# Masks of two attentions, the order of two output chunks and the gates of single heads, in a three-layer kernel

## The edit

The mask of the latent attention is no longer a matmul: rows 64 and 96 of the rotary operands qr_t and kr_t, which held zeros, now hold the two factors of the mask. The mask of the differential attention covers 256 columns, by a strided view, where it covered 384. The first two chunks of the product with b_w_out take their units in turns, two and two, as those of a_w_out do. The differential heads are gated one by one, at units of their own, and transposed two units later than before (one later for the last pair). The rotation of two heads of the query is one series of 6 operations of VectorE, where it was two series of 6.

```diff
 UNITS = [(c, i) for c in range(NCH) for i in range(len(CHUNKS[c][3]) // 2)]
-n = UNITS.index((C_OUT, 0))
-UNITS[n:n + 16] = [(C_OUT + c, 2 * g + i) for g in range(4) for c in range(2) for i in range(2)]
+for first in (C_OUT, C_OUTB):
+    n = UNITS.index((first, 0))
+    UNITS[n:n + 16] = [(first + c, 2 * g + i) for g in range(4) for c in range(2) for i in range(2)]
 DONE = [max(u for u, (c, _) in enumerate(UNITS) if c == n) + 1 for n in range(NCH)]
 JUST_DONE = {u: c for c, u in enumerate(DONE)}
 FIRST = [next(u for u, (c, _) in enumerate(UNITS) if c == n) for n in range(NCH)] + [len(UNITS)]
...
 MLA_FROM, MLA_STEP = FIRST[C_SBQ] + 3, 5
 SB_FROM, SB_STEP = FIRST[C_MG], 4
-Z2_AT = [FIRST[C_ZB] + at for at in (9, 19, 24, 32)]
-GATE_AT = [FIRST[C_ZB] + at for at in (10, 20, 25, 34)]
-OG_AT = [at + 2 for at in GATE_AT]
-
-QU_AT = [FIRST[C_QUP + 2] + 1, FIRST[C_QUP + 2] + 2, FIRST[C_QUP + 3] + 2, FIRST[C_KVUP] + 1]
+Z2_AT = [FIRST[C_ZB] + at for at in (10, 20, 25, 32)]
+GATE_AT = [FIRST[C_ZB] + at for at in (11, 12, 21, 22, 26, 27, 33, 35)]
+OG_AT = [FIRST[C_ZB] + at for at in (14, 24, 29, 37)]
+
+QU_AT = [FIRST[C_QUP + 3] + at for at in (-1, 0, 2, 3)]
 HG_AT = {"mg": [FIRST[C_MG + 1] + 5, FIRST[C_SG] + 5], "sg": [FIRST[C_SG + 1] + 5, FIRST[C_OUT2] + 4]}
...
 PI_LOW = 3.1415925
...
                 chain.dma_start(pair_products(n, 0), pair_products(n, 1), accum_op=ALU.add)\
                     .then_inc(S[f"pair{n % SUMS}_summed"], 16)
             pool.wait_ge(S["d_scores"], HEADS)
-            chain.memset(qr_t[:, :, :], 0.0).then_inc(S["rope_padded"], 1)
+            chain.memset(qr_t[:, :, :], 0.0).then_inc(S["rope_zero"], 1)
+            pool.wait_ge(S["rope_zero"], 1)
+            chain.memset(kr_t[64:65, 64:P], MASKED)
+            chain.memset(kr_t[96:97, P + 64:SEQ], MASKED)
+            chain.memset(qr_t[64:65, :, 0:64], 1.0)
+            chain.memset(qr_t[96:97, :, P:P + 64], 1.0).then_inc(S["rope_padded"], 1)
         @block.scalar
...
                     if j < 2:
                         transposed(act, f"q{j + 2}")
                     else:
-                        act.wait_ge(S["d_gated"], j - 1)
+                        act.wait_ge(S["d_gated"], 2 * (j - 1))
                     evacuate(C_ZB + j, stage_at(j % 2), ACT.Silu, r_x1)
                     want(EXP_LN)
                 if u in OG_AT:
...
                         if i % 2:
                             ins.then_inc(S["t_hi_ready"], 1)
-                if s == 2 and C_OUTB < c <= C_CQ:
-                    j = c - C_OUTB - 1
+                if C_OUTB <= JUST_DONE.get(u - 2, 0) < C_CQ:
+                    j = JUST_DONE[u - 2] - C_OUTB
                     hi_parts(f"v{j}", "B", 4 * j, "pre_norm_w_2")
                 if u == FIRST[C_CQ] + 2:
                     act.wait_ge(S["x2_ready"], 4)
...
                 if 0 <= h < HEADS and b == 2:
                     refined[h] = note(refine(f"o{h}"))
                 if u in GATE_AT:
-                    j = GATE_AT.index(u)
+                    h = GATE_AT.index(u)
+                    j = h // 2
                     dve.wait_ge(S["chunk_read_act"], acts_up_to(C_ZB + j))
-                    dve.wait_ge(S["dve_chain"], refined[2 * j + 1])
-                    for h in (2 * j, 2 * j + 1):
-                        for tok in range(TT):
-                            a = heads_out[:, h % 4, tok, :]
-                            ins = V.scalar_tensor_tensor(
-                                a, a, root[f"o{h}"]["r"][:, tok:tok + 1],
-                                stage[:, j % 2, tok, 256 * (h % 2):256 * (h % 2) + 256], ALU.mult, ALU.mult)
+                    dve.wait_ge(S["dve_chain"], refined[h])
+                    for tok in range(TT):
+                        a = heads_out[:, h % 4, tok, :]
+                        ins = V.scalar_tensor_tensor(
+                            a, a, root[f"o{h}"]["r"][:, tok:tok + 1],
+                            stage[:, j % 2, tok, 256 * (h % 2):256 * (h % 2) + 256], ALU.mult, ALU.mult)
                     ins.then_inc(S["d_gated"], 1)
                 if u in OG_AT:
                     lo_parts("A", 4 * OG_AT.index(u), lambda i: sub_gain[:, i % 2:i % 2 + 1])
-                if s == 0 and C_OUTB < c <= C_CQ:
-                    add_residual(c - 1, "x2_ready")
-                if s == 2 and C_OUTB < c <= C_CQ:
-                    lo_parts("B", 4 * (c - C_OUTB - 1), gain_of("pre_norm_w_2", 4 * (c - C_OUTB - 1)))
+                if C_OUTB <= JUST_DONE.get(u, 0) < C_CQ:
+                    add_residual(JUST_DONE[u], "x2_ready")
+                if C_OUTB <= JUST_DONE.get(u - 2, 0) < C_CQ:
+                    j = JUST_DONE[u - 2] - C_OUTB
+                    lo_parts("B", 4 * j, gain_of("pre_norm_w_2", 4 * j))
                 if u == FIRST[C_CQ] + 6:
                     variance("x2", 1.0 / D)
                     refine("x2").then_inc(S["x2_scale_ready"], 1)
...
                 if s == 0 and C_QUP < c <= C_KVUP:
                     j = c - C_QUP - 1
                     dve.wait_ge(S["chunk_read_act"], acts_up_to(c - 1))
-                    tmp = [rope[:, i, :, :] for i in (4, 5, 0, 1)]
-                    for h in range(2):
-                        a = qu_stage[:, j % 2, :, h * 192 + DH:h * 192 + DH + ROT].unsqueeze(2)
-                        ins = rotate(a, 1, (tmp[2 * h].unsqueeze(2), tmp[2 * h + 1].unsqueeze(2)))
-                        if h == 0:
-                            note(ins)
-                    ins.then_inc(S["qu_roped"], 1)
+                    if j > 0:
+                        dve.wait_ge(S["qu_roped"], j)
+                    both = qu_stage[:, j % 2, :, :].rearrange("p t (h n) -> p t h n", h=2)[:, :, :, DH:DH + ROT]
+                    rotate(both, 2, [rope[:, i:i + 2, :, :].rearrange("p h t n -> p t h n") for i in (4, 0)])\
+                        .then_inc(S["qu_roped"], 1)
                 for m, c0, k0 in (("mg", C_MG, 8), ("sg", C_SG, 0)):
                     if u in HG_AT[m]:
...
             pieces = [(0, 0, 0), (P, P, 0), (2 * P, P, P)]
-            def masked_scores(banks, operands):
-
-                for bank in banks:
-                    T.matmul(PS[:, bank, 0:3 * P], mask_rows[:, 0:P], mask_rows[:, P:4 * P], start=True, stop=False)
-                for bank, pairs in zip(banks, operands):
-                    for f, q0, k0 in pieces:
-                        for i, (q, k) in enumerate(pairs):
-                            ins = T.matmul(PS[:, bank, f:f + P], q[:, q0:q0 + P], k[:, k0:k0 + P],
-                                           start=False, stop=f == 2 * P and i == len(pairs) - 1)
+            def scores(bank, pairs, begun):
+
+                for f, q0, k0 in pieces:
+                    for i, (q, k) in enumerate(pairs):
+                        ins = T.matmul(PS[:, bank, f:f + P], q[:, q0:q0 + P], k[:, k0:k0 + P],
+                                       start=not begun and f == 0 and i == 0,
+                                       stop=f == 2 * P and i == len(pairs) - 1)
                 return ins
+
+            def masks(bank):
+
+                both = PS[:, bank, 0:3 * P].rearrange("p (b n) -> p b n", n=P)[:, 0:3:2, :]
+                T.matmul(both, mask_rows[:, 0:P],
+                         mask_rows[:, P:4 * P].rearrange("p (b n) -> p b n", n=P)[:, 0:3:2, :],
+                         start=True, stop=False)
             def staged(buf):
                 return lambda tok, i: stage[:, buf, tok, i * P:(i + 1) * P]
...
                         pe.wait_ge(S["t_copied"], COPY_NO[f"q{h // 2}"] + 1)
                         if h:
                             pe.wait_ge(S["on_ready"], h)
-                        masked_scores((6, 7), [[(q_t[:, 2 * h + m, :], k_t[:, 2 * h + m, :])] for m in range(2)])\
+                        masks(6)
+                        masks(7)
+                        scores(6, [(q_t[:, 2 * h, :], k_t[:, 2 * h, :])], begun=True)
+                        scores(7, [(q_t[:, 2 * h + 1, :], k_t[:, 2 * h + 1, :])], begun=True)\
                             .then_inc(S["d_scores"], 1)
                     if b == 3:
                         pe.wait_ge(S["d_probs"], h + 1)
...
                             .then_inc(S["d_out"], 1)
                 if u in OG_AT:
                     j = OG_AT.index(u)
-                    pe.wait_ge(S["d_gated"], j + 1)
+                    pe.wait_ge(S["d_gated"], 2 * (j + 1))
                     transpose_chunk(f"og{j}", lambda tok, i: heads_out[:, (2 * j + i // 2) % 4, tok,
                                                                        (i % 2) * P:(i % 2 + 1) * P])
-                if s == 2 and C_OUTB < c <= C_CQ:
-                    j = c - C_OUTB - 1
+                if C_OUTB <= JUST_DONE.get(u - 2, 0) < C_CQ:
+                    j = JUST_DONE[u - 2] - C_OUTB
                     pe.wait_ge(S["x2_ready"], j + 1)
                     transpose_chunk(f"v{j}", rows(j))
                 if u == FIRST[C_CKV] + 4:
...
```

(4 more changed lines are left out.)

## What the kernel has to compute

```python
def _diff_attention(q, k, v, lam):            # 8 heads, two score maps each, 256 tokens
    ...
        mask = key_chunk[None, :] <= q_chunk[:, None]      # chunks of 64 tokens
        sc = jnp.einsum("bqhmd,bkhmd->bhmqk", q_blk, k, preferred_element_type=jnp.float32)
        p = jax.nn.softmax(jnp.where(mask, sc, -jnp.inf), axis=-1).astype(v.dtype)
        o = jnp.einsum("bhmqk,bkhe->bqhme", p, v)
        return o[:, :, :, 0] - lam * o[:, :, :, 1]

def _diff_layer(x, k, v, norm_g, w_in, q_norm_g, lam_p, subln_g, w_out, layer_idx):
    ...
    o = _rms_norm(o, subln_g) * (1.0 - lam_init)
    o = o.reshape(bsz, s, DIFF_V) * jax.nn.silu(z)         # z: the second half of h @ w_in
    return x + o @ w_out

def hybrid_layer(x, cos, sin, pre_norm_w, w_in, q_norm_w, w_q_up, ...):
    ...
    q_full = (rms_norm(c_q, q_norm_w) @ w_q_up).reshape(b, s, MLA_HEADS, MLA_QK_DIM)
    q_nope, q_rot = jnp.split(q_full, [MLA_NOPE_DIM], axis=-1)       # 128 and 64 wide
    q_rot = apply_rope(q_rot, cos[:, :, None, :], sin[:, :, None, :])
    ...
    k_rot = apply_rope(k_rope, cos, sin)                             # one for all 8 heads
    o_b = from_heads(chunk_causal_softmax_attention(q_mla, k_mla, v_mla.transpose(0, 2, 1, 3)))
```

## Baseline

| | us |
|---|---|
| median of 3 runs | 1298.65 |
| lowest and highest | 1298.42 and 1300.09 |
| the profiled execution, own time | 1300.06 |
| the profiled execution, span | 1298.2 |
| PE busy | 1283.5 (99%) |
| PEld busy (weight loads, beside PE) | 1056.1 (81%) |
| DVE busy | 832.7 (64%) |
| ACT busy | 795.5 (61%) |
| POOL busy | 38.1 (3%) |
| share of PE in the chain that ended last | 89% |
| idle of PE before the mask matmuls, L1416 | 0.5 |
| mean granted TensorE clock | 0.999 of full |

### One profiled run, no edit

How to read it: one execution, slowest core, us unless ns; L and a number is a source line. 1 busy time by engine, 2 the same in 40 slices (tenths; PEclk the granted TensorE clock), 3 DMA queues, 4 the chain that set the end, 5 groups by cost and what they waited for, 6 DMA issues and landing times.

```text
span 1298.2 us, 16244 instructions
## 1 busy us (share of the span) xinstructions
PE 1283.5 (99%) x6015; PEld 1056.1 (81%) x6015; DVE 832.7 (64%) x1283; ACT 795.5 (61%) x1302; POOL 38.1 (3%) x89
## 2 busy tenths in 40 slices
PE   9999999999999999999999999999999999999997
PEld 7877777778888888888888887889888888888886
DVE  5689999988556665446666666555644444566545
ACT  6599999966547554445556665446844444666543
POOL 1011111100000000000000000000000000000000
PEclk9999999999999999999999999999999999999999
DMA  7789999965566656665544445665655556655563
GB/s 264 231 241 271 282 275 285 261 193 176 183 191 182 190 180 194 194 194 184 167 148 153 146 150 176 192 183 160 180 150 153 154 159 186 190 164 157 177 194 133
DMA packets 124935, 248.08 MB, mean 191 GB/s; under 512 B 7837, under 2 KB 12569, under 8 KB 124697
## 3 DMA queue, kind: packets, MB, share of 16 engines
q1 hardware_dynamic: 119496, 227.63, 55.7%
q0 software_dynamic: 5328, 19.40, 7.8%
q10 hardware_dynamic: 32, 0.01, 0.0%
HBM read 225.51 MB, written 2.10 MB: 175 GB/s over the span
## 4 chain that ended last, share of the span: by engine, by line
PE 89%; ACT 5%; DVE 3%; DMA 2%; issue 1%; SPq 0%; DVEq 0%; ACTq 0%
PE PS L1485 26%; PE PS L1487 26%; PE PS L1486 26%; PE PS L1406 3%; ACT w_hi L500 2%; DMA w_raw<-in_a_w_in 2%; PE PS L1420 2%; PE PS L1473 2%; ACT tap_products L926 1%; ACT L481 1%; DVE w_lo L960 1%; DMA tap_products<-tap_products 1%; DVE heads_out L1297 1%; ACT stage L558 0%; ACT work L756 0%
## 5 line engine op out<-in xcount | busy, mean ns | idle before, releaser
L960 DVE TENSOR_TENSOR w_lo<-w_raw,w_hi 128x1024 fp32r<-128x1024 f32 (+2 forms) x413 | 499.0, 1210 | 386.5 <-ACT w_hi L500 384.8
L500 ACT ACTIVATE w_hi<-w_raw 128x1024 fp32r<-128x1024 f32 (+2 forms) x413 | 431.1, 1047 | 386.4 <-PE PS L1487 373.8
L1485 PE MATMUL PS<-w_hi,actA_hi 128*128 128x512 f32 (+1 forms) x884 | 349.1, 395 | 1.4 <-DVE actA_lo L975 1.2
L1487 PE MATMUL PS<-w_hi,actA_lo 128*128 128x512 f32 (+1 forms) x884 | 342.8, 388 | 0.0
L1486 PE MATMUL PS<-w_lo,actA_hi 128*128 128x512 f32 (+1 forms) x884 | 342.3, 387 | 0.0
L1485 PE MATMUL PS<-w_hi,actB_hi 128*128 128x512 f32 (+1 forms) x768 | 305.0, 397 | 0.0
L1487 PE MATMUL PS<-w_hi,actB_lo 128*128 128x512 f32 (+1 forms) x768 | 297.3, 387 | 0.0
L1486 PE MATMUL PS<-w_lo,actB_hi 128*128 128x512 f32 (+1 forms) x768 | 296.5, 386 | 0.0
L1485 PEld LDWEIGHTS PS<-w_hi,actA_hi 128*128 128x128 f32 x884 | 166.0, 188 | 37.5 <-issue 3.3
L1486 PEld LDWEIGHTS PS<-w_lo,actA_hi 128*128 128x128 f32 x884 | 166.1, 188 | 33.8 <-issue 1.9
L1487 PEld LDWEIGHTS PS<-w_hi,actA_lo 128*128 128x128 f32 x884 | 165.9, 188 | 33.9
(11 more groups left out here) (238 smaller groups left out, 781.3 us busy)
## 6 DMA issues: line engine op xcount, KB each, us to landing
w_raw<-in_a_w_in SPq DMA_DIRECT2D x96, 512.0 KB, 6.5
w_raw<-in_w_in SPq DMA_DIRECT2D x88, 512.0 KB, 3.7
w_raw<-in_w_kv SPq DMA_DIRECT2D x64, 512.0 KB, 4.1
w_raw<-in_b_w_in SPq DMA_DIRECT2D x64, 512.0 KB, 3.8
tap_products<-tap_products POOLq DMA_DIRECT2D x37, 512.0 KB, 7.7
w_raw<-in_a_w_out SPq DMA_DIRECT2D x32, 512.0 KB, 3.9
w_raw<-in_b_w_out SPq DMA_DIRECT2D x32, 512.0 KB, 3.8
w_raw<-in_w_out SPq DMA_DIRECT2D x32, 512.0 KB, 4.3
```

Source lines behind the costliest of these rows:

```text
L500: nc.scalar.activation(split_slot(u)[0], w_raw[:, RAW_SLOT[u], 0:2 * w], ACT.Copy)\
L960: V.tensor_tensor(wl, w_raw[:, RAW_SLOT[u], 0:2 * w], wh.bitcast(F32), ALU.subtract)\
L1485: T.matmul(bank, ah, wh[:, kk, :], start=first and kk == 0, stop=False)
L1487: ins = T.matmul(bank, al, wh[:, kk, :], start=False, stop=last and kk == 1)
```

## On the chip

The kernel needs nearly the same time, 0.35% less.

| | before | after |
|---|---|---|
| median, us | 1298.42 (5 runs) | 1294.11 (5 runs) |
| lowest and highest, us | 1298.21 and 1300.09 | 1293.22 and 1295.63 |
| profiled execution: own time, span, us | 1300.06, 1298.2 | 1294.54, 1291.9 |
| PE busy, us | 1283.5 | 1279.8 |
| instructions | 16244 | 16215 |

The ratio is 0.9965, with a 95% interval of 0.995 to 0.9979: 4.3 us less, between 2.7 and 6.5. The time of before is that of the runs made beside after.

The account below looks back on a forecast made before the run. TensorE, busy for 99% of the span, was taken as the bound. Terms 1.4 + 0.6 + 1.8 + 0.8 = 4.6 us off 1298.65 gave 1294.1, with new waits 1294.3 us; range 1292.6 to 1296.9.

Parts of the forecast that it names:

- new waits: Whole kernel: a little time lost to waits that the change adds, taking the forecast from 1294.1 to 1294.3 us.
- The latent masks: Latent attention: eight mask matmuls go, each 0.18 us before the next instruction starts, other products keeping their shape; 1.4 us.
- The narrower differential masks: Differential attention: 256 of 384 mask columns save 0.08 us of a pair's 0.34; 0.6 us for eight heads.
- The gates: Differential attention: ending waits before three masks (0.5 us) and last transposes (0.7), plus 0.6 of overlap; 1.8 us.
- What ends the waits: Differential attention: gates one by one, ahead of later transposes, should end the waits at masks and last transposes; within the 1.8 us.
- The interleaved chunks: Output chunks: no count changes, last gated parts get four more units before being read, no wait ends; 0 us.
- The rotation: Query rotation: it holds TensorE 0.9 us, 1.1 with overlap; half as many, wider operations give back 0.8 us.
- The way to a slower kernel: Early second chunk waits for Silu's banks, weight splits late in seven units, some 1 us each: 1301.5 us; slower 0.03.

## Afterwards

### Why the forecast time held, and which terms were off

The kernel became faster because TensorE, busy for 99% of the span, lost two kinds of load: mask matmuls (2.1 us by the traces) and short waits for VectorE and ScalarE (3.1 us). Both are read from the starts of large products that all kernels have. From the last latent head to the end both kernels take 220.5 us. The forecast was 1294.3 us and the measurement 1294.11. That they lie so close is in part luck: by the traces the parts make 5.3 us where the forecast had 4.6, less 0.2 for new waits; so the forecast gain was 0.7 to 0.9 us short. The medians differ by 4.3 us, with an interval of 2.7 to 6.5, which holds both sums. The forecast also started from 1298.65 us, where the runs of before made beside those of after have 1298.42.

- **The latent masks, forecast 1.4 us: 1.6 us.** The forecast took the 0.18 us that one mask matmul held TensorE, times eight. With the mask moved into the rotary operands and nothing else changed, the stretch with the eight heads became 1.61 us shorter, 0.20 a head, and the kernel took 1297.85 us against 1299.31. The places of the masks gave 1.40 us of it, as forecast. The other 0.2 us came in the units just behind: a few large products there start 0.227 us after the one before, where with the mask they started 0.236 us after it. Rows 64 and 96 of the operands were multiplied as zeros before, so the mask in them costs nothing.
- **The narrower differential masks, forecast 0.6 us: 0.5 us, by two errors that cancel.** The forecast counted 0.08 us a pair and not the full third, 0.11, on the ground that part of a mask does not stream. That ground failed: a pair went from 0.34 to 0.23 us, and at the place of the masks the eight heads gave 0.83 us. But 0.27 us was lost again in the units behind them, where a few large products start 0.236 us after the one before instead of 0.227. With only the gates and the order changed, and masks and rotation as before, the stretch of the differential attention and the output chunks became 2.47 us shorter; with the whole change, 3.01; the difference is 0.54 us. Why the products behind a mask are a little slower or faster is open.
- **The gates, forecast 1.8 us: 2.5 us, by that same stretch. This is the term that was mis-sized.** The forecast counted the waits that the profile names, 0.5 us before three masks and 0.7 us before the last transposes, with 0.16 us more for each of the four. These it had about right: some 0.3 us at each mask and 0.88 us at the transposes. Each of the three gates had a second cost, 0.21 us, that the list of waits does not show. ScalarE did the gate's Silu with its two table loads ahead of the copy of the transposed probabilities, so the product with the values started late: its first matmul 0.34 us after the large product before it and the second 0.32 us after the first, where 0.23 and 0.22 are normal. Each of the two delays is shorter than the 0.16 us by which matmuls are drawn over each other, so no idle time appears. The change moved the Silu one unit later. With the Silu one unit earlier again, and all else as after, the first two of these places cost 0.2 us each again, and the third 0.8 us, since there the copies of other transposes now stood ahead of it too.
- **What ends the waits was named only in part.** The forecast said that gates one by one, ahead of transposes that come later, would end them. With the gates in pairs again, but at the units of the second one of each pair, the stretch of the differential attention took 548.93 us against 548.95: the same. What ended the waits at the masks is that the gates now stand behind VectorE's copy of a head's output, on which the next mask waits, and not ahead of it. The split into single heads is worth nothing that can be measured at these places; single gates at the old places were not run.
- **The interleaved chunks, forecast 0: 0.7 us, as a condition.** It is true that the order ends no wait of the kernel before. But the last transposes come one unit later, and without the new order the high and low parts made from them are read too early: with only the order undone, TensorE waited for the low parts, starting 0.82 us after the matmul before where 0.23 is normal, and the same stretch grew by 0.68 us. The forecast knew that the order gives these parts more units before they are read (it said four; the list of units makes it six), but asked only which wait of the kernel before that would end, and not whether the later transposes need it.
- **The rotation, forecast 0.8 us: 0.66 us.** Six operations on 128 elements take 1.54 us, from 921.72 to 923.26, where twelve on 64 took 2.20, from 920.74 to 922.94. With only the rotation undone TensorE's wait is 0.95 us again and the stretch with the query rotation takes 105.29 us against 104.66. A wait of 0.3 us remains with the change.
- **The way to a slower kernel, late splits after the early second chunk, did not happen.** The one wait for a late split (w_lo) that before has, 0.2 us, is there after too, and no other. (The prediction's time for it, 1301.5 us, is 0.2 us more than 1294.3 and seven times 1 us; nothing rests on it.)

The kernel before, at the first of the three gates (ACT's timeline, PE's, DVE's, then PE's again): the Silu with its table loads ahead of probs_t, the late product with the values, the gates ahead of the copy, and the mask that waits for the copy:

```profile
694.16 1.28 ACT L481 ACT_TABLE_LOAD   x1
695.45 1.27 ACT L558 ACTIVATE stage<-PS,st 128x512 f32<-128x512 f32 x2
696.74 1.28 ACT L481 ACT_TABLE_LOAD   x1
698.03 0.49 ACT L610 ACTIVATE probs_t<-PS 128x384 f32<-128x384 f32 x1
```

```profile
698.24 0.39 PE L1487 MATMUL PS<-w_hi,actB_lo 128*128 128x512 f32 x1
698.58 0.70 PE L1602 MATMUL PS<-aux,probs_t 128*128 128x256 f32 x2
```

```profile
700.64 1.67 DVE L1297 SCALAR_TENSOR_TENSOR heads_out<-heads_out,st,stage 128x256 f32<-128x256 f32 x4
702.23 0.68 DVE L1169 COPY heads_out<-PS 128x512 f32<-128x512 f32 x1
```

```profile
702.51 0.39 PE L1487 MATMUL PS<-w_hi,actB_lo 128*128 128x512 f32 x1
703.06 0.48 PE L1416 MATMUL PS<-mask_rows 128*128 128x384 bf16 x2 [0.16 <-DVE heads_out L1169]
```

DVE's rows for the rotation of one pair of heads after:

```profile
921.72 0.28 DVE L1144 TENSOR_TENSOR rope<-heads_out,rope 128x128 f32<-128x128 f32 x1
921.92 0.28 DVE L1145 TENSOR_TENSOR rope<-heads_out,rope 128x128 f32<-128x128 f32 x1
922.24 0.29 DVE L1146 TENSOR_TENSOR heads_out<-heads_out,rope 128x128 f32<-128x128 f32 x1
...
922.98 0.28 DVE L1149 TENSOR_TENSOR heads_out<-heads_out,rope 128x128 f32<-128x128 f32 x1
```

An operation of twice the size takes 0.28 us instead of 0.22, and starts 0.20 us after the one before instead of 0.14: most of the cost of so small an operation does not depend on its size.

How to read a TensorE that is 99% busy: busy time fell by 3.7 us while the span fell by 6.3, and after is 99% busy as well. The Trainium skill, in "Trainium Kernel Development and Optimization", section Performance Expectations, calls matmul busy time a bad metric for how close a kernel is to roofline (the limit that the hardware sets), because matmuls are pipelined. The trace agrees that they are: a 512-column matmul is drawn 0.39 us long and the next one starts 0.23 us later. So a delay under 0.16 us leaves no idle time at all.

What stays open is the run-to-run spread. The convolution layer, with the same instructions in all kernels, ended between 279.12 and 280.71 us in the profiled executions, a spread of over a third of the gain. The traces place most of it at one wait of TensorE, for the convolved values (aux): 1.5 us in before, 0.7 us after, and none in the run with the latent mask alone. Ahead of it ScalarE's split of a weight waits for its DMA, and starts 1.5 us later in before than in that run, as much as the wait differs. Before, then the latent mask alone (ACT's timeline, then PE's):

```profile
269.56 1.06 ACT L500 ACTIVATE w_hi<-w_raw 128x1024 fp32r<-128x1024 f32 x1 [0.90 <-DMA w_raw<-in_a_w_in]
274.72 1.09 PE L1561 MATMUL PS<-ident,aux 128*128 128x128 f32 x8 [1.51 <-DVE aux L1081]
```

```profile
268.03 1.06 ACT L505 ACTIVATE w_hi<-w_raw 128x1024 fp32r<-128x1024 f32 x1 [3.43 <-DMA w_raw<-in_a_w_in]
273.19 1.09 PE L1575 MATMUL PS<-ident,aux 128*128 128x128 f32 x8
```

Why the transfer lands when it does was not traced.

### What to carry to other kernels

When one engine is the bound, measure a change by the distance between two instructions that both kernels have, on either side of the place that changed: it showed parts of 0.5 us that the runs' own times, 1 to 2 us apart, could not. Look for delays in the distances between starts and not only in the list of waits, since overlap hides the first 0.16 us of each. Before a piece of side work is split, try it in another place of its engine's queue: behind whatever the bounding engine waits for next, a piece of 1.66 us cost nothing. A part of a change that ends no wait can still be what another part needs: here the later transposes were free only with the new order of the chunks. A constant that has to be added to a product can ride in rows of the operands that are multiplied as zeros anyway.

### What the runs showed of the hardware

A switch between two ScalarE functions of different tables cost 1.28 us each way here and no more: in the kernel before, the load at 696.74 begins 0.02 us after the operation before it ends (695.45 + 1.27), and the next operation begins with the load's end (698.03 after 696.74 + 1.28). The Trainium skill, in "ScalarE: Activation LUTs", section What ACT_TABLE_LOAD costs, gives about 1283 ns for the load and about 1380 ns more for a drain; the trace agrees with the first number, and no drain can be seen beside these loads.

A bfloat16 mask matmul of 384 columns between float32 products costs 0.18 us by its own distance, and its removal gave 0.20 us a head: behind seven of the eight heads the large products of the next unit gained 0.03 us more in sum. Two such masks took 0.34 us, and 0.23 us at 256 columns each, in proportion to the columns.
